# A reciprocal of softplus taken from VectorE and computed as a power on GpSimd, and four small VectorE steps one convolution step earlier

## The chip, the cores and the metric

One core of one Trainium2 chip runs the whole program. The time is device microseconds from one launch to its end. Five engines work side by side, each with its own list of instructions: TensorE (PE), VectorE (DVE), ScalarE (ACT), GpSimd (POOL) and SyncE (SP, which here only starts transfers). Each engine takes its list in order; engines wait for each other by semaphores.

## The reference, cut to what matters

The program is a chain of residual blocks over 256 positions of width 1024: five gated feed-forward layers, one Mamba-2 mixer, one latent-attention mixer and one block with three mixers. The change touches the Mamba-2 mixer alone, and there the step size `dt`:

```python
proj = h @ w_in
z, xbc, dt = proj[..., :2048], proj[..., 2048:2048 + 4096], proj[..., 2048 + 4096:]   # dt: 256 x 32 heads
xbc = silu(causal_depthwise_conv(xbc, conv_w, conv_b))
dt  = softplus(dt + dt_bias)
a   = -exp(a_log)
acs = cumsum(dt * a)                       # the decay between positions
y   = ssd(xs, dt, a, bm, cm) + d_skip * xs # needs dt and acs
```

The kernel computes softplus as max(x, 0) + log(1 + e) with e = exp(-|x|), and log(1 + e) as ln(1 + e) times e / d, with d = (1 + e) - 1 as rounded, plus e where d is zero. The division e / d is the part that is changed.

## The kernel before, in words

All weights stream from HBM in blocks of at most 128 x 2048 numbers through three slots. For each block ACT makes the high part (`whi`, line 319), DVE the low part (`wlo = raw - whi`, line 324, one `TENSOR_TENSOR` with both inputs in SBUF), and PE multiplies with both parts. A slot's `wlo` has to be there before PE starts a block of this stage (`mul_features`, line 426, waits for `lo_done`; its matmuls are lines 431 to 433), so each engine's place in its own list decides when PE can go on.

The stage in question is the Mamba-2 input projection with its convolution. A loop of 16 steps (`NXB = 16`) runs on three engines, each in its own function:

- PE (`ssm_pe`): step i multiplies block `nx + i` into a PSUM bank, 48 matmuls. At step 8 it also transposes rows of `hrow` and waits for that on the semaphore `dta`.
- ACT (`ssm_act`): step i makes `whi` of block `nx + i + 2`, evicts the product of step i into `conv_acc` (line 1106) and applies silu to the one before (line 1111). In steps 1 and 2 it computes e and ln(1 + e) of the small array `hrow`.
- DVE (`ssm_dve`): step i first makes `wlo` of block `nx + i + 2` (`lo_upto`), then adds the other three taps of the convolution (`conv_dve`, line 1120, six instructions). After certain steps it does something for `dt`: `dt_reciprocal` after step 3, `decay_sums` (a product and a running sum) after step 5, `sums_hi` after 7, `sums_lo` after 9, two small copies after 10.
- POOL (`ssm_pool`): `dt_quotient` and `dt_value`, a chain of elementwise operations on `hrow`, 32 partitions (heads) by 256 positions. `own.link` lets each wait for the one before. In the middle it hands `hrow[:, H_Q, :]` to DVE by the semaphore `dq`, DVE replaces it with its reciprocal (line 1226), and POOL goes on.

`decay_sums` waits for the semaphore `dt`, which POOL's last instruction of `dt_value` (line 1339) raises. While DVE waits there, everything behind it in DVE's list waits, the next `wlo` first. All orders are written out by hand; no scheduler moves them.

Of the kernel before, what the change touches and what calls it, by code (L numbers as in the profile page):

```python
# [27 lines left out]
ALU = mybir.AluOpType  # L28
# [4 lines left out]
SEQ = 256  # L33
# [11 lines left out]
D_INNER, SSM_HEADS, SSM_P, SSM_N, SSM_G = 2048, 32, 64, 128, 8  # L45
# [66 lines left out]
def build(nc, x, positions, norm_w, ffn_w_gate, ffn_w_up, ffn_w_down, ssm_w_in, ssm_conv_w,  # L112
# [5 lines left out]
    with ctx:  # L118
        ctx.enter_context(nc.allow_non_contiguous_dma(reason="small tables and narrow columns"))

        def sb(name, shape, dt=FP32, where=ctx, align=32):
            return where.enter_context(nc.sbuf_tensor(name, shape, dt, align_bytes=align))

        def sem(name):
            return ctx.enter_context(nc.semaphore(name))

        def sems(prefix, names):
            return {n: sem(f"{prefix}_{n}") for n in names.split()}
# [113 lines left out]
        neghalf = sb("neghalf", [P, 16])  # L242
# [34 lines left out]
        var = sb("var", [P, NT])  # L277
# [66 lines left out]
        def mul_rows(pe, n, it, k0, nk, width, banks, first, last, Xh=XTh, Xl=XTl, ready=None, part=None):  # L344


            s, part = n % SLOTS, part or range(nk)
            wait_high(pe, n, it)
            for k in part:
                if ready is not None:  # L350
                    pe.wait_ge(*ready(k0 + k))
                sl = slice(k * width, (k + 1) * width)
                for t in range(NT):
                    ts_ = slice(t * P, (t + 1) * P)
                    by_high(pe, banks[t], Xh[:, k0 + k, ts_], Xl[:, k0 + k, ts_], whi[s][:, sl], first and k == 0)
            wait_block(pe, n, it)
            for k in part:
                sl = slice(k * width, (k + 1) * width)
                for t in range(NT):
                    m = pe.matmul(banks[t], Xh[:, k0 + k, t * P:(t + 1) * P], wlo[s][:, sl], start=False,  # L360
                                  stop=last and k == nk - 1)
            if part[-1] == nk - 1:
                m.then_inc(block_used, 1)
            return m
# [341 lines left out]
        def lo_upto(dve, at, n):  # L706
            while at.n <= min(n, NB - 1):
                split_lo(dve, at.n)
                at.n += 1
# [223 lines left out]
        hrow = sb("hrow", [SSM_HEADS, 8, SEQ], where=ssm_ctx)  # L933
        by_rank = aT[0:2 * SSM_HEADS, :, :].rearrange("p a (r n) -> p (a r) n", n=SEQ)
        H_X, H_E, H_LN, H_D, H_Q, H_DT, H_DA, H_ACS = range(8)
# [9 lines left out]
        masked = sb("masked", [P, SEQ], FP32R, where=ssm_ctx)  # L945
# [14 lines left out]
        with ExitStack() as sub:  # L960
            gTh = sb("gTh", [P, D_INNER // P, SEQ], FP32R, where=sub, align=LINE)
            gTl = sb("gTl", [P, D_INNER // P, SEQ], FP32R, where=sub, align=LINE)
        ssm_ctx.close()
        A = sems("ssm", "in xb e dq dt dta dtN coln acc tap silu turned nat z b masked e_done m dx y y_read yz sq var r gs "
                        "gt gh gl")
        NXB = 16
        SEG2 = psD[:, 0, :]
# [5 lines left out]
        def xbc_tiles(i):  # L973

            return (16 + 2 * i, 17 + 2 * i) if i < 8 else (2 * (i - 8), 2 * (i - 8) + 1)

        def ssm_pe(pe):
            nd, nx, nz, no = N["dt"], N["bc"], N["z_rest"], N["ssm_out"]
            def z_steps(slot):

                step = Z_STEPS[slot]
                while step < Z_STEPS[slot + 1]:
# [3 lines left out]
                    if h == 0 and s0 == 0:  # L986
                        pe.wait_ge(*((A["z"], q) if q > 1 else (A["tap"], 14)))
                    mul_rows(pe, nz + k, 0, 4 * h, 4, 512, Z_BANKS, h == 0, h == 1, part=range(s0, s1))
# [6 lines left out]
            for i in range(NXB + 2):  # L995
                if i == NXB:
                    z_steps(0)
                if i == 3:
                    pe.wait_ge(A["z"], 1)
                if 1 <= i < NXB:  # L1000
                    if i >= 3:
                        pe.wait_ge(A["tap"], max(i - 3, 1))
                    mul_features(pe, nx + i, psD[:, FEATURE_BANK[i % 4], :])
                if i == 8:
                    pe.wait_ge(A["dta"], 1)
                    for kind, row in enumerate((H_DT, H_ACS)):
                        for t in range(NT):
                            c = (kind * NT + t) * SSM_HEADS
                            m = pe.transpose(psS[:, c:c + SSM_HEADS], hrow[:, row, t * P:(t + 1) * P],
                                             ident[0:SSM_HEADS, 0:SSM_HEADS])  # L1010
                    m.then_inc(A["dtN"], 1)
                b = i - 10
                if b >= 0:
                    pe.wait_ge(A["silu"], 8 + b + 1)
                    if b >= 2:
# [194 lines left out]
        def ssm_dve(dve, at, own):  # L1210
# [10 lines left out]
                dve.scalar_tensor_tensor(out=hrow[:, H_Q, :], in0=hrow[:, H_X, :], scalar=-1.0, in1=hrow[:, H_X, :],  # L1221
                                         op0=ALU.mult, op1=ALU.max).then_inc(A["xb"], 1)

            def dt_reciprocal():
                dve.wait_ge(A["dq"], 1)
                dve.reciprocal(hrow[:, H_Q, :], hrow[:, H_Q, :]).then_inc(A["dq"], 1)

            def decay_sums():
                dve.wait_ge(A["dt"], 1)
                own.link(dve.tensor_scalar(hrow[:, H_DA, :], hrow[:, H_DT, :], expa[:, 0:1], -1.0, ALU.mult, ALU.mult))  # L1230
# [18 lines left out]
            for i in range(NXB):  # L1249
                lo_upto(dve, at, nx + i + 2)  # L1250
                conv_dve(dve, own, A, i, xbc_tiles(i), ssm_taps)
                if i == 3:
                    dt_reciprocal()
                if i == 5:
                    decay_sums()
                if i == 7:
                    sums_hi()
                if i == 9:
                    sums_lo()
                if i == 12:  # L1260
                    mla_tables_dve(dve, own)
                if i == 10:
                    dve.wait_ge(A["dtN"], 1)
                    dve.tensor_copy(hcol[:, 0, :, :].rearrange("p t h -> p (t h)"), psS[:, 0:NT * H])
                    dve.tensor_scalar(hcol[:, 1, :, :].rearrange("p t h -> p (t h)"), psS[:, NT * H:2 * NT * H], -1.0,
                                      None, ALU.mult).then_inc(A["coln"], 1)
# [10 lines left out]
            for g in range(-1, SSM_G):  # L1277
                gs = slice(g * 256, (g + 1) * 256)
                if g + 1 < SSM_G:
# [3 lines left out]
                    for part, w, k in ((slice(0, HALF), SEQ, slice(0, SEQ)), (slice(HALF, SSM_R * TRI), P, slice(SEQ, TRI))):  # L1283
                        m = dve.tensor_tensor(mix[:, part].rearrange("p (r n) -> p r n", n=w),
                                              decay[:, part].rearrange("p (r n) -> p r n", n=w),
                                              psT[:, k].unsqueeze(1).to_broadcast([P, SSM_R, w]), ALU.mult)
# [3 lines left out]
                if g >= 0:  # L1290
                    dx = dxs[:, g % 2, :, :]
# [6 lines left out]
                if g >= 0:  # L1298
# [4 lines left out]
                    for t in range(NT):  # L1303
                        m = dve.tensor_scalar(zs[:, t, gs], zs[:, t, gs], grstd[:, g, t:t + 1], None, ALU.mult)
# [6 lines left out]
        def ssm_pool(pool, own):  # L1311
            def by_head(g, col):
                return col[:, g * SSM_R:(g + 1) * SSM_R].unsqueeze(2).to_broadcast([P, SSM_R, SSM_P])

            def inputs(g):
                if g >= 2:
                    pool.wait_ge(A["yz"], g - 1)
                x = [xs_nat[:, t, g * 256:(g + 1) * 256].rearrange("p (r n) -> p r n", r=SSM_R) for t in range(NT)]
                for t in range(NT):
                    pool.tensor_tensor(dxs[:, g % 2, t, :].rearrange("p (r n) -> p r n", r=SSM_R), x[t],  # L1320
                                       by_head(g, dskip), ALU.mult)
                for t in range(NT):
                    m = pool.tensor_tensor(x[t], x[t], by_head(g, hcol[:, 0, t, :]), ALU.mult)
                m.then_inc(A["dx"], 1)
            def dt_quotient():
                pool.wait_ge(A["e"], 2)
                own.link(pool.tensor_scalar(hrow[:, H_D, :], hrow[:, H_E, :], 1.0, -1.0, ALU.add, ALU.add))
                pool.tensor_scalar(hrow[:, H_Q, :], hrow[:, H_D, :], 1e-30, None, ALU.max).then_inc(A["dq"], 1)
                pool.wait_ge(A["dq"], 2)
                own.link(pool.tensor_tensor(hrow[:, H_Q, :], hrow[:, H_E, :], hrow[:, H_Q, :], ALU.mult))  # L1330
                own.mark(pool.tensor_scalar(hrow[:, H_D, :], hrow[:, H_D, :], 0.0, None, ALU.is_equal))
                own.link(pool.tensor_scalar(hrow[:, H_X, :], hrow[:, H_X, :], 0.0, None, ALU.max))
                own.link(pool.tensor_tensor(hrow[:, H_D, :], hrow[:, H_D, :], hrow[:, H_E, :], ALU.mult))

            def dt_value():
                pool.wait_ge(A["e"], 3)
                own.link(pool.tensor_tensor(hrow[:, H_Q, :], hrow[:, H_Q, :], hrow[:, H_LN, :], ALU.mult))
                own.link(pool.tensor_tensor(hrow[:, H_Q, :], hrow[:, H_Q, :], hrow[:, H_D, :], ALU.add))
                pool.tensor_tensor(hrow[:, H_DT, :], hrow[:, H_X, :], hrow[:, H_Q, :], ALU.add).then_inc(A["dt"], 1)

            dt_quotient()
            dt_value()
            pool.wait_ge(A["in"], 48)
            pool.wait_ge(A["coln"], 1)
            for g in range(2):
                pool.wait_ge(A["nat"], g + 1)
                inputs(g)
            for g in range(SSM_G):
                pool.wait_ge(A["var"], g + 1)
                pool.tensor_tensor(grstd[:, g, :], gvar[:, g, :], neghalf[:, 0:NT], ALU.pow).then_inc(A["r"], 1)  # L1350
                if g + 2 < SSM_G:
                    pool.wait_ge(A["nat"], g + 3)
                    inputs(g + 2)
# [1296 lines left out]
```

## Time and profile before

| | us |
|---|---|
| median of 3 runs | 1791.44 (1791.3 to 1793.13) |
| the profiled execution | 1791.3 |
| its span, first to last instruction | 1789.6 |
| PE busy | 1743.1 (97% of the span) |
| DVE busy | 1228.4 (69%) |
| ACT busy | 869.7 (49%) |
| POOL busy | 84.1 (5%) |

The span is what the trace's times count from; 1.7 us of the execution lie around it. Busy shares are averages over stages with different limits. A timeline row is one or several like instructions: where it starts, how long they took together, and in brackets how long the engine had stood idle and what released it. PEclk is the granted TensorE clock, 1.00 being 2.4 GHz and 0.50 being 1.2 GHz.

### The profile page before, as it was taken

The numbers are of one execution on the slowest core, as the hardware profiler recorded it, in microseconds if no ns is written. First come the engines' busy times: TensorE is split into PE (matmuls) and PEld (weight loads), VectorE is DVE, ScalarE is ACT, GpSimd is POOL, SyncE is SP. The second block draws the span as 40 slices with busy tenths as digits, with TensorE's granted clock in tenths as the row PEclk, the third lists the DMA queues.
The fourth block names the chain that finished last, engine by engine and source line by source line (L and its number), as shares of the span: only waits on it lengthen the run. The fifth ranks groups of instructions, "written<-read, shape, count | busy, mean of one in ns | idle before, by whom it ended". The sixth has DMA issues, their size and how long they took to land.

```text
span 1789.6 us, 24715 instructions
## 1 busy us (share of the span) xinstructions
PE 1743.1 (97%) x9514; PEld 1499.6 (84%) x9514; DVE 1228.4 (69%) x1412; ACT 869.7 (49%) x1058; POOL 84.1 (5%) x131
## 2 busy tenths in 40 slices
PE   8999999999999999999799999999999999989998
PEld 7888899778888888888678888897887788878887
DVE  6766798565867677667758666885566765567666
ACT  5444576754444444436435444664436643454443
POOL 0000021220000000001100000002000100000000
PEclk9999999989999999999699999999999999999999
DMA  8555465224655465544115555452564454436552
GB/s 265 188 188 188 146 194 181 96 77 136 223 196 189 164 203 192 187 161 171 53 65 188 188 188 204 142 191 107 178 208 141 152 194 149 164 130 212 188 189 93
DMA packets 213392, 298.26 MB, mean 167 GB/s; under 512 B 12421, under 2 KB 168650, under 8 KB 213322
## 3 DMA queue, kind: packets, MB, share of 16 engines
q1 hardware_dynamic: 213258, 297.27, 49.2%
q8 instruction: 47, 0.77, 0.2%
q14 instruction: 23, 0.19, 0.0%
q10 hardware_dynamic: 64, 0.02, 0.0%
HBM read 296.21 MB, written 1.05 MB: 166 GB/s over the span
## 4 chain that ended last, share of the span: by engine, by line
PE 93%; DVE 3%; ACT 2%; issue 1%; POOL 1%; DMA 0%; DVEq 0%; SPq 0%; POOLq 0%; ACTq 0%
PE PS L440 26%; PE PS L446 13%; PE PS L341 12%; PE PS L342 11%; PE PS L396 7%; PE PS L360 4%; PE PS L431 2%; PE PS L433 2%; PE PS L432 2%; PE PS L335 1%; PE PS L337 1%; PE PS L336 1%; PE PS L729 1%; ACT whi L319 0%; PE PS L1058 0%
## 5 line engine op out<-in xcount | busy, mean ns | idle before, releaser
L319 ACT ACTIVATE whi<-raw 128x2048 fp32r<-128x2048 f32 (+3 forms) x283 | 534.3, 1890 | 422.8 <-PE PS L446 311.8
L324 DVE TENSOR_TENSOR wlo<-raw,whi 128x2048 fp32r<-128x2048 f32 (+3 forms) x283 | 638.7, 2260 | 145.5 <-ACT whi L319 144.8
L440 PE MATMUL PS<-XT,whi 128*128 128x512 f32 x2016 | 506.9, 394 | 3.6 <-ACT whi L782 2.5
L440 PEld LDWEIGHTS PS<-XT,whi 128*128 128x128 f32 x2016 | 368.2, 190 | 73.0 <-issue 4.2
L446 PEld LDWEIGHTS PS<-XT,wlo 128*128 128x128 f32 x2016 | 274.6, 191 | 18.9
L446 PE MATMUL PS<-XT,wlo 128*128 128x256 f32 x2016 | 281.3, 283 | 0.0
L342 PE MATMUL PS<-whi,aT 128*128 128x512 f32 x400 | 156.3, 391 | 0.0
L341 PE MATMUL PS<-whi,aT 128*128 128x512 f32 x400 | 156.2, 390 | 0.0
L341 PE MATMUL PS<-whi,XT 128*128 128x512 f32 (+2 forms) x320 | 125.2, 393 | 0.1
L342 PE MATMUL PS<-whi,XT 128*128 128x512 f32 (+2 forms) x320 | 122.1, 383 | 0.0
L624 ACT ACTIVATE aT<-ff_a 128x512 fp32r<-128x512 f32 x50 | 31.6, 631 | 172.3 <-PE PS L396 162.9
L669 DVE TENSOR_REDUCE ff_a<-PS 128x512 f32<-128x1024 f32 x55 | 67.3, 1223 | 64.6 <-PE PS L446 64.6
L431 PE MATMUL PS<-XT,whi 128*128 128x256 f32 x352 | 100.2, 285 | 0.1
L433 PE MATMUL PS<-XT,wlo 128*128 128x256 f32 x352 | 99.6, 283 | 0.0
L432 PE MATMUL PS<-XT,whi 128*128 128x256 f32 x352 | 99.6, 283 | 0.0
L396 PE MATMUL PS<-wlo,aT 128*128 128x512 f32 x400 | 98.8, 389 | 0.0
L658 DVE TENSOR_REDUCE ff_s<-PS 128x512 f32<-128x1024 f32 x55 | 67.3, 1224 | 39.1 <-PE PS L446 32.4
L677 DVE TENSOR_TENSOR aT<-ff_a,aT 128x512 fp32r<-128x512 f32 x50 | 34.6, 691 | 84.3 <-ACT aT L624 84.3
L396 PEld LDWEIGHTS PS<-wlo,aT 128*128 128x128 f32 x400 | 75.1, 188 | 15.6
L342 PEld LDWEIGHTS PS<-whi,aT 128*128 128x128 f32 x400 | 75.3, 188 | 14.4
L341 PEld LDWEIGHTS PS<-whi,aT 128*128 128x128 f32 x400 | 75.3, 188 | 14.1
L360 PE MATMUL PS<-wlo,XT 128*128 128x512 f32 (+2 forms) x320 | 78.6, 382 | 0.0
(434 smaller groups left out, 2268.5 us busy)
## 6 DMA issues: line engine op xcount, KB each, us to landing
raw<-in_w_in SPq DMA_DIRECT2D x112, 512.0 KB, 4.3
raw<-in_ffn_w_up SPq DMA_DIRECT2D x88, 512.0 KB, 4.2
raw<-in_ffn_w_down SPq DMA_DIRECT2D x88, 512.0 KB, 4.1
raw<-in_ffn_w_gate SPq DMA_DIRECT2D x87, 512.0 KB, 4.2
raw<-in_ssm_w_in SPq DMA_DIRECT2D x48, 512.0 KB, 4.4
raw<-in_w_ffn_in SPq DMA_DIRECT2D x44, 512.0 KB, 4.2
raw<-in_w_ffn_out SPq DMA_DIRECT2D x22, 512.0 KB, 3.9
raw<-in_ssm_w_out SPq DMA_DIRECT2D x16, 512.0 KB, 4.0
```

Of the source, the lines that this page charges most:

```text
L319: act.activation(whi[s][:, 0:size], raw[s][:, 0:size], ACT.Copy).then_inc(hi_done, 1)
L324: dve.tensor_tensor(wlo[s][:, 0:size], raw[s][:, 0:size], whi[s][:, 0:size].bitcast(FP32), ALU.subtract).then_inc(lo_done, 1)
L341: pe.matmul(o, lh, rh, start=start, stop=False)
L342: pe.matmul(o, ll, rh, start=False, stop=False)
L360: m = pe.matmul(banks[t], Xh[:, k0 + k, t * P:(t + 1) * P], wlo[s][:, sl], start=False, stop=last and k == nk - 1)
L396: m = pe.matmul(bank(t, c), lefts[k][0](t), wlo[s][:, sl], start=False, stop=last and k == 1)
L431: pe.matmul(o, whi[s][:, sl], XTh[:, k, :], start=(k == 0), stop=False)
L432: pe.matmul(o, whi[s][:, sl], XTl[:, k, :], start=False, stop=False)
L433: m = pe.matmul(o, wlo[s][:, sl], XTh[:, k, :], start=False, stop=(k == KD - 1))
L440: return pe.matmul(o, whi[n % SLOTS][:, sl], XT[:, k, :, :].rearrange("p a n -> p (a n)"), start=(k == 0), stop=False)
L446: return pe.matmul(o[:, 0:SEQ], wlo[n % SLOTS][:, sl], XTh[:, k, :], start=False, stop=(k == KD - 1))
L658: dve.tensor_reduce(out=ff_s[:, :, :], in_=halves_of(gate), axis=AX.X, op=ALU.add)\
```

## The change

The semaphore `dq` and DVE's `dt_reciprocal` go. POOL no longer stops in the middle of `dt_quotient`: it raises `hrow[:, H_Q, :]` to the power -0.5 with a new instruction over 32 x 256 elements (the exponent is one column of the constant tile `neghalf`, read 256 times), squares the result, and continues as before. On DVE the four steps that follow `dt` come one convolution step earlier: `decay_sums` after step 4, `sums_hi` after 6, `sums_lo` after 8, the two copies after 9.

```diff
-            def dt_reciprocal():
-                dve.wait_ge(A["dq"], 1)
-                dve.reciprocal(hrow[:, H_Q, :], hrow[:, H_Q, :]).then_inc(A["dq"], 1)
-
...
                 conv_dve(dve, own, A, i, xbc_tiles(i), ssm_taps)
-                if i == 3:
-                    dt_reciprocal()
-                if i == 5:
+                if i == 4:
                     decay_sums()
-                if i == 7:
+                if i == 6:
                     sums_hi()
-                if i == 9:
+                if i == 8:
                     sums_lo()
                 if i == 12:
                     mla_tables_dve(dve, own)
-                if i == 10:
+                if i == 9:
                     dve.wait_ge(A["dtN"], 1)
...
             def dt_quotient():
                 pool.wait_ge(A["e"], 2)
                 own.link(pool.tensor_scalar(hrow[:, H_D, :], hrow[:, H_E, :], 1.0, -1.0, ALU.add, ALU.add))
-                pool.tensor_scalar(hrow[:, H_Q, :], hrow[:, H_D, :], 1e-30, None, ALU.max).then_inc(A["dq"], 1)
-                pool.wait_ge(A["dq"], 2)
+                own.link(pool.tensor_scalar(hrow[:, H_Q, :], hrow[:, H_D, :], 1e-30, None, ALU.max))
+                own.link(pool.tensor_tensor(hrow[:, H_Q, :], hrow[:, H_Q, :],
+                                            neghalf[0:SSM_HEADS, 0:1].to_broadcast([SSM_HEADS, SEQ]), ALU.pow))
+                own.link(pool.tensor_tensor(hrow[:, H_Q, :], hrow[:, H_Q, :], hrow[:, H_Q, :], ALU.mult))
                 own.link(pool.tensor_tensor(hrow[:, H_Q, :], hrow[:, H_E, :], hrow[:, H_Q, :], ALU.mult))
```

POOL's list at this place before, from the last norm ahead of the mixer to the end of `dt_value`:

```order
L870 TENSOR_TENSOR rstd<-var,neghalf 128x2 x2
L1327 TENSOR_SCALAR hrow<-hrow 32x256
L1328 TENSOR_SCALAR hrow<-hrow 32x256
L1330 TENSOR_TENSOR hrow<-hrow 32x256
L1331 TENSOR_SCALAR hrow<-hrow 32x256
L1332 TENSOR_SCALAR hrow<-hrow 32x256
L1333 TENSOR_TENSOR hrow<-hrow 32x256
L1337 TENSOR_TENSOR hrow<-hrow 32x256
L1338 TENSOR_TENSOR hrow<-hrow 32x256
L1339 TENSOR_TENSOR hrow<-hrow 32x256
```

The same place of POOL's list in the changed kernel (its line numbers are four to six lower for the same code):

```order
L870 TENSOR_TENSOR rstd<-var,neghalf 128x2 x2
L1321 TENSOR_SCALAR hrow<-hrow 32x256
L1322 TENSOR_SCALAR hrow<-hrow 32x256
L1323 TENSOR_TENSOR hrow<-hrow,neghalf 32x256
L1325 TENSOR_TENSOR hrow<-hrow 32x256
L1326 TENSOR_TENSOR hrow<-hrow 32x256
L1327 TENSOR_SCALAR hrow<-hrow 32x256
L1328 TENSOR_SCALAR hrow<-hrow 32x256
L1329 TENSOR_TENSOR hrow<-hrow 32x256
L1333 TENSOR_TENSOR hrow<-hrow 32x256
L1334 TENSOR_TENSOR hrow<-hrow 32x256
L1335 TENSOR_TENSOR hrow<-hrow 32x256
```

Two instructions are new, the power (L1323 of the changed kernel) and the square (L1325); between L1322 and L1323 there is no wait for DVE any more. Next DVE's list before, from the reciprocal after step 3 to the first `wlo` behind `decay_sums`:

```order
L1226 RECIPROCAL hrow<-hrow 32x256
L324 TENSOR_TENSOR wlo<-raw,whi 128x2048
L1120 SCALAR_TENSOR_TENSOR conv_acc<-PS,cols,conv_acc 128x255 x2
L1120 SCALAR_TENSOR_TENSOR conv_acc<-PS,cols,conv_acc 128x254 x2
L1120 SCALAR_TENSOR_TENSOR conv_acc<-PS,cols,conv_acc 128x253 x2
L324 TENSOR_TENSOR wlo<-raw,whi 128x2048
L1120 SCALAR_TENSOR_TENSOR conv_acc<-PS,cols,conv_acc 128x255 x2
L1120 SCALAR_TENSOR_TENSOR conv_acc<-PS,cols,conv_acc 128x254 x2
L1120 SCALAR_TENSOR_TENSOR conv_acc<-PS,cols,conv_acc 128x253 x2
L1230 TENSOR_SCALAR hrow<-hrow,expa 32x256
L1231 SCALAR_TENSOR_TENSOR hrow<-ones,hrow 32x256
L324 TENSOR_TENSOR wlo<-raw,whi 128x2048
```

DVE's list in the changed kernel, from the `wlo` of step 4 on:

```order
L324 TENSOR_TENSOR wlo<-raw,whi 128x2048
L1120 SCALAR_TENSOR_TENSOR conv_acc<-PS,cols,conv_acc 128x255 x2
L1120 SCALAR_TENSOR_TENSOR conv_acc<-PS,cols,conv_acc 128x254 x2
L1120 SCALAR_TENSOR_TENSOR conv_acc<-PS,cols,conv_acc 128x253 x2
L1226 TENSOR_SCALAR hrow<-hrow,expa 32x256
L1227 SCALAR_TENSOR_TENSOR hrow<-ones,hrow 32x256
L324 TENSOR_TENSOR wlo<-raw,whi 128x2048
```

The reciprocal is gone, and the product and the running sum of `decay_sums` (L1230 and L1231 before, L1226 and L1227 now) stand one `wlo` and six convolution instructions earlier. The lists of PE, ACT and SP are as they were.

## Rows read from the trace of the kernel before

**Rows 1.** The page's chain of waits, shares of the span by engine.
```profile
PE 93%; DVE 3%; ACT 2%; issue 1%; POOL 1%; DMA 0%; DVEq 0%; SPq 0%; POOLq 0%; ACTq 0%
```

**Rows 2.** Waits of PE from 200 to 420: us, times, longest.
```profile
PE PS L1058 <- DVE dxs L1293: 2.0, 1, 2.0
```

**Rows 3.** Timeline of POOL around the change: start, us, instruction, idle before.
```profile
224.56 1.08 POOL L1327 TENSOR_SCALAR hrow<-hrow 32x256 f32<-32x256 f32 x1 [23.05 <-ACT hrow L1147]
225.72 2.89 POOL L1328 TENSOR_SCALAR hrow<-hrow 32x256 f32<-32x256 f32 x1
242.24 2.65 POOL L1330 TENSOR_TENSOR hrow<-hrow 32x256 f32<-32x256 f32 x1 [13.63 <-DVE hrow L1226]
244.98 0.85 POOL L1331 TENSOR_SCALAR hrow<-hrow 32x256 f32<-32x256 f32 x1
...
246.73 0.73 POOL L1333 TENSOR_TENSOR hrow<-hrow 32x256 f32<-32x256 f32 x1
247.54 2.67 POOL L1337 TENSOR_TENSOR hrow<-hrow 32x256 f32<-32x256 f32 x1
...
251.09 0.73 POOL L1339 TENSOR_TENSOR hrow<-hrow 32x256 f32<-32x256 f32 x1
```

**Rows 4.** Timeline of DVE over the same stretch.
```profile
225.62 2.28 DVE L324 TENSOR_TENSOR wlo<-raw,whi 128x2048 fp32r<-128x2048 f32 x1
...
230.41 2.28 DVE L324 TENSOR_TENSOR wlo<-raw,whi 128x2048 fp32r<-128x2048 f32 x1
...
240.43 1.73 DVE L1226 RECIPROCAL hrow<-hrow 32x256 f32<-32x256 f32 x1
...
244.23 2.66 DVE L1120 SCALAR_TENSOR_TENSOR conv_acc<-PS,cols,conv_acc 128x255 f32<-128x255 f32 x6
246.81 2.81 DVE L324 TENSOR_TENSOR wlo<-raw,whi 128x2048 fp32r<-128x2048 f32 x1
...
252.12 0.33 DVE L1230 TENSOR_SCALAR hrow<-hrow,expa 32x256 f32<-32x256 f32 x1
252.49 0.68 DVE L1231 TENSOR_TENSOR_SCAN hrow<-ones,hrow 32x256 f32<-32x256 f32 x1
...
289.57 2.69 DVE L1120 SCALAR_TENSOR_TENSOR conv_acc<-PS,cols,conv_acc 128x255 f32<-128x255 f32 x6 [1.13 <-ACT conv_acc L1106]
```

**Rows 5.** Timeline of ACT: two evictions released by PE.
```profile
240.98 1.02 ACT L1106 ACTIVATE conv_acc<-PS,cols 128x256 f32<-128x256 f32 x2 [2.17 <-PE PS L433]
...
246.74 1.02 ACT L1106 ACTIVATE conv_acc<-PS,cols 128x256 f32<-128x256 f32 x2 [2.42 <-PE PS L433]
```

**Rows 6.** Groups of POOL by line and shape: busy us, mean ns.
```profile
L1320 POOL TENSOR_TENSOR dxs<-xs_nat,dskip 128x256 f32<-128x256 f32 x16 | 9.8, 634 | 34.4 <-ACT xs_nat L1207 34.4
...
L870 POOL TENSOR_TENSOR rstd<-var,neghalf 128x2 f32<-128x2 f32 x8 | 5.6, 704 | 893.3 <-DVE var L808 893.3
...
L2196 POOL TENSOR_TENSOR post_rstd<-var,neghalf 128x1 f32<-128x1 f32 x4 | 2.2, 548 | 255.2 <-DVE var L2180 255.2
...
L1796 POOL TENSOR_TENSOR mrs<-mvar,neghalf 128x4 f32<-128x4 f32 x1 | 1.0, 1009 | 7.6 <-DVE mvar L1669 7.6
```

**Rows 7.** Who waited for instructions that read neghalf: us, times.
```profile
  DVE cn L1672: 1.1, 1
  DVE cn L1648: 0.8, 1
```

**Rows 8.** Stretches of 5 us: PE, PEld, DVE, ACT, POOL busy, then PEclk.
```profile
855.00:860.00 5.00, 1.91 (x8) 1.45 (x8) 4.86 (x10) 0.00 (x0) 0.99 (x1) 0.50 0.00 0
860.00:865.00 5.00, 4.07 (x20) 3.47 (x20) 4.08 (x11) 1.28 (x3) 0.00 (x0) 0.55 0.00 0
865.00:870.00 5.00, 4.10 (x30) 2.82 (x28) 1.41 (x4) 4.52 (x8) 0.00 (x0) 1.00 0.00 0
...
875.00:880.00 5.00, 5.00 (x20) 4.32 (x20) 3.80 (x8) 2.76 (x6) 0.00 (x0) 0.50 0.00 0
...
890.00:895.00 5.00, 4.70 (x20) 4.19 (x20) 3.69 (x9) 2.02 (x8) 0.00 (x0) 0.50 0.25 68
```

More of the change, by code:

```diff
@@ L963, in build @@
         ssm_ctx.close()
-        A = sems("ssm", "in xb e dq dt dta dtN coln acc tap silu turned nat z b masked e_done m dx y y_read yz sq var r gs "
+        A = sems("ssm", "in xb e dt dta dtN coln acc tap silu turned nat z b masked e_done m dx y y_read yz sq var r gs "
                         "gt gh gl")
```

## The prediction

> **What bounds the kernel now.** I read the chain of waits first. PE makes up 93% of the work that ended last [rows 1], so an edit on DVE or POOL counts only where it lets PE start earlier or makes it stand. Then PE's own waits around the change: the largest between 200 and 420 us is one of 2.0 us, in the scores' last step behind this stage [rows 2]; in the convolution loop, 218 to 314 us, the list has none of PE. In this loop PE needs 5.76 us for a block: ACT's two evictions that PE releases start at 240.98 and 246.74 [rows 5]. They belong to steps 4 and 5, so PE began step 4 at 240.98 - 5.76 = 235.2. POOL's timeline shows the `dt` chain: it runs until 228.6, stands 13.6 us until DVE's reciprocal has come, and goes on from 242.24 to 251.82 [rows 3]. DVE's timeline shows the list in which the reciprocal stood (1.73 us at 240.43) and that DVE is close behind PE [rows 4].
>
> **What is removed: the reciprocal and POOL's stand of 13.6 us.** The reciprocal is 1.73 us of DVE in a stage where PE waits for nobody, so it buys nothing there. Could the lead reach a later wait? At 289.57 DVE stood idle 1.13 us until ACT had evicted PE's product [rows 4]; whatever lead DVE has is given back at such places, since it is then tied to PE. Value 0; the bounds are -1.7 us (all of it reaches PE) and 0. POOL's stand goes too, but what follows from that hangs on what POOL now does in its place.
>
> **What is added: a power and a square over 32 x 256.** The square is an elementwise product like L1333, 0.73 us [rows 3], and a wait before it of 0.08 (246.73 + 0.73 to 247.54). The power has no instruction of its size in this trace. Its nearest rows are the powers with `neghalf`: 548 ns for one column, 704 for two (most of those, too), 1009 for four, all on 128 partitions [rows 6]. That is (1009 - 548) / 3 = 154 ns for each further column, and 548 - 154 = 394 ns that every one pays. DVE's waits for the results agree, 0.8 us for two columns and 1.1 for four [rows 7], so it is not only a way in which the spans are drawn. What does the number of partitions do? A product over 32 x 256 takes 0.73 us (L1333), one over 128 x 256 takes 0.63 (L1320 [rows 6]): a quarter of the partitions brings no discount, the columns alone count. Then
>
> 394 + 256 x 154 = 39,800 ns, 39.8 us.
>
> The other end is an ordinary product of that shape, 0.73 us [rows 3]: a power that costs by the column only while it is short. A straight line through three points, where the slope from one to two columns (156 ns) and from two to four (152) are alike, speaks for the upper end, and I take 39.8; both ends stay in the range.
>
> The GpSimd page of the Trainium skill (GPSIMD Engine Reference, section 3.1, the side-by-side accounting) puts an elementwise instruction with two inputs at about 2.6 cycles an element at 1.2 GHz; as an estimate from that page 256 columns are 256 x 2.6 / 1.2 = 0.55 us and a dispatch. The product's row agrees with that, the power's rows do not: by the page's figure nothing would be late, by the rows 35 us are.
>
> **When the power starts.** Nothing before it changes. L1328 begins at 225.72 and ends at 228.61 [rows 3], so the power runs from 228.7 to 228.7 + 39.8 = 268.5.
>
> **Who is behind it, first: the next `wlo`.** The rows show that POOL and DVE's L324 shut each other out. L1328 takes 2.89 us where such an instruction has 0.85 (L1331), and ends 0.7 us after the L324 that began at 225.62 and ended at 227.90; L1330 and L1337, 2.65 and 2.67 us where L1333 has 0.73, do so behind the next ones [rows 3, 4]. And the other way round: the L324 at 246.81 takes 2.81 instead of 2.28 us; L1333 was under way and ended at 247.46, and 249.62 is 2.16 us after that. So L324 waits until a running POOL instruction is done. The reciprocal and the convolution (L1120, which reads PSUM and one SBUF tile) ran beside POOL at their usual length.
>
> The Trainium skill (SBUF — State Buffer, the section on SBUF's two separate sides) says that the port pair which VectorE and GpSimd share is an exclusive lock held for the full instruction, also against a VectorE instruction with two SBUF inputs. By that rule the L324 behind the power stands for all of it; by a sharing of the port it would only run longer. The rows above agree with the lock, on instructions of under 1 us; none here is long.
>
> DVE asks for the `wlo` of block 4 at 230.41 [rows 4]. In the changed kernel it gets it at 268.5 and has it 2.2 us later, at 270.7. PE's step 4 needs it and would have begun at 235.2:
>
> 270.7 - 235.2 = 35.5 us of standing.
>
> **Second: `decay_sums`, now after step 4.** From the power's end POOL has the square (0.8) and then what took from 242.24 to 251.82, 9.6 us: `dt` is there at 268.5 + 10.4 = 278.9, a little later if more of it falls on L324s. DVE restarts at 268.5: L324 2.2, steps 2 and 3 with 2.6 and 2.2 each time, so at 278 it has block 6. Step 4's eviction needs PE's step 4 (270.7 + 5.8 = 276.5, and 3 us more if PE is slow then), so DVE ends that convolution at 280 to 284 and finds `dt` there. Behind `decay_sums` (0.33 + 0.68) block 7 is done by 288 at the latest; PE wants it at 270.7 + 3 x 5.76 = 288 or later. So the second wait costs 0, at most 2. The three other moved steps follow it at the same distance as before and wait for nothing new.
>
> **Third: the clock after the stand.** PE stood for some us around 855 in this trace, and its granted clock fell to 0.50 (1.2 GHz). After PE had gone on, with 8 matmuls in the 5 us to 860, it stood at 0.55 over 860 to 865 and at 1.00 from 865 on [rows 8]. Taking about 6.5 us of work at half speed, that is 3.2 us lost. Between 875 and 895, in attention, it was 0.50 for 20 us (the first and last of four rows [rows 8]), which would be 10 us: upper bound 10, lower bound 0, value 3.2, as the loop here is dense matmuls like those up to 850.
>
> **Sum**, against the profiled execution: 1791.3 + 35.5 + 3.2 + 0 (reciprocal) + 0 (second wait) = 1830.0. The median of the runs, 1791.44, is within 0.2 us of that execution, so 1830 stands for both. In short form the price is (power - 4.3 us) + clock: 4.3 us is what the loop can bear before PE stands.
>
> **Rivals.**
>
> *The lock doesn't hold for the whole power.* DVE then goes on to step 4's end (about 245.2, the reciprocal being gone) and waits there for `dt` until 268.5 + 10.4 = 278.9. Block 7 is done at 278.9 + 0.1 + 1.0 + 2.2 = 282.2; PE wanted it at 235.2 + 3 x 5.76 = 252.5. PE stands 29.7 us, with the clock 33: 1824. For it: no POOL instruction longer than 3 us is in the trace to show how it holds the port. Against it: L324 waited for L1333 to its very end.
>
> *A wide power costs like any product* (0.73 us, up to the 4.3 us that the loop bears). Then `dt` is there at about 240, before DVE asks at 245, PE never stands, and the time stays: 1791.4, at best 1790 should some lead reach PE. For it: the three rows of powers are all tiny, and POOL's products are cheap at 256 columns. Against it: three points on a line.
>
> *Something between*, say half the price for each column because only 32 partitions have work, or a loop that gets better when long: power 20 us, stand 15.7, clock 3.2, so 1810.
>
> *A dearer power* (numbers near 1e-30 or other than the near-one variances of the small powers, or PE slow for 10 us): 1837 to 1845.
>
> **How the numbers follow.** The line with the lock 66%; without the lock 12%; something between 6%; dearer 7%; as cheap as a product 9%. The first one's own range is 1827 to 1836. From 1820 to 1838 holds the first, the second and part of the dearer: about 8 in 10. A difference of 0.2%, 3.6 us, is about what can be told from no change here. Slower: the first four, 90%. Of the cheap case nearly all falls within 0.2%: same 8%, faster 2%, since not even the whole reciprocal, 1.7 us, would be 0.2%.
>
> **What would show it.** In the changed kernel's profile: POOL's L1323 with about 39.8 us from 228.7; an L324 on DVE that begins near 230.4 and takes 40 us, or stands that long before it; PE idle from 235.2 to about 270.7 with that `wlo` as its releaser; a granted clock under 1.00 for some 6 us behind it; the `dt` instruction ending near 279 to 281 with DVE not waiting for it. Were L324 back at 2.28 us beside the power and DVE idle before L1226, the second case holds. A power of a few us and no idle PE would make the prediction wrong altogether; a PE that stands but later makes it up would too, and I see no slack that could do that, at 97% busy.

## The result and the profile after

The changed kernel takes 1821.62 us (median of 4 runs, 1820.53 to 1822.68), the kernel before 1791.37 in the same session: ratio 1.0163, 95% interval 1.015 to 1.0176. The 1830 forecast was 8 us too high, inside the range of 1820 to 1838. The profiled execution has a span of 1818.9 us against 1789.6, 29.3 us more, and the rest of this section says where they lie.

The page's chain of waits of the changed kernel, by engine and by line; PE had 93% before [rows 1]:

```profile
PE 84%; issue 5%; POOL 4%; DVE 3%; ACT 2%; DMA 1%; SPq 0%; DVEq 0%; POOLq 0%; ACTq 0%
PE PS L440 25%; PE PS L446 13%; PE PS L341 11%; PE PS L342 11%; PE PS L396 7%; PE PS L360 3%; POOL hrow L1323 2%; PE PS L431 1%; PE PS L432 1%; PE PS L433 1%; PE PS L335 1%; PE PS L337 1%; PE PS L336 1%; PE PS L729 1%; ACT whi L319 1%
```

POOL now has 4% of the chain, and one line of it, L1323, has 2%. Its timeline, where [rows 3] stood before:

```profile
225.94 2.89 POOL L1322 TENSOR_SCALAR hrow<-hrow 32x256 f32<-32x256 f32 x1
228.91 41.15 POOL L1323 TENSOR_TENSOR hrow<-hrow,neghalf 32x256 f32<-32x256 f32 x1
270.14 0.60 POOL L1325 TENSOR_TENSOR hrow<-hrow 32x256 f32<-32x256 f32 x1
...
273.38 0.71 POOL L1329 TENSOR_TENSOR hrow<-hrow 32x256 f32<-32x256 f32 x1
...
275.76 0.71 POOL L1335 TENSOR_TENSOR hrow<-hrow 32x256 f32<-32x256 f32 x1
```

The power is the only instruction that is new in size: 41.15 us from 228.91. The square behind it is 0.60. From the power's end at 270.06 to the last row's end at 276.47 the chain takes 6.4 us.

DVE's timeline over the same stretch, to be read beside [rows 4]:

```profile
230.63 2.28 DVE L324 TENSOR_TENSOR wlo<-raw,whi 128x2048 fp32r<-128x2048 f32 x1
...
235.84 2.29 DVE L324 TENSOR_TENSOR wlo<-raw,whi 128x2048 fp32r<-128x2048 f32 x1 [0.33 <-ACT whi L319]
...
240.65 2.28 DVE L324 TENSOR_TENSOR wlo<-raw,whi 128x2048 fp32r<-128x2048 f32 x1
242.84 2.68 DVE L1120 SCALAR_TENSOR_TENSOR conv_acc<-PS,cols,conv_acc 128x255 f32<-128x255 f32 x6
276.51 0.34 DVE L1226 TENSOR_SCALAR hrow<-hrow,expa 32x256 f32<-32x256 f32 x1 [30.99 <-POOL hrow L1335]
276.88 0.68 DVE L1227 TENSOR_TENSOR_SCAN hrow<-ones,hrow 32x256 f32<-32x256 f32 x1
277.49 2.25 DVE L324 TENSOR_TENSOR wlo<-raw,whi 128x2048 fp32r<-128x2048 f32 x1
```

Three `wlo` instructions (L324) start while the power runs, and each takes its usual 2.28 or 2.29 us. DVE goes on to the end of step 4 and stands 31.0 us ahead of `decay_sums`, until POOL's L1335 has ended. Waits of PE from 200 to 420 us, where [rows 2] had 2.0 us as the largest:

```profile
PE PS L431 <- DVE wlo L324: 27.2, 1, 27.2
PE PS L1058 <- DVE dxs L1287: 2.0, 1, 2.0
```

PE stands 27.2 us, at its step 7, for the `wlo` that DVE makes after `decay_sums`. ACT's evictions, which PE releases, give the same from the other side (compare [rows 5]):

```profile
246.93 1.02 ACT L1106 ACTIVATE conv_acc<-PS,cols 128x256 f32<-128x256 f32 x2 [2.42 <-PE PS L433]
...
252.69 1.02 ACT L1106 ACTIVATE conv_acc<-PS,cols 128x256 f32<-128x256 f32 x2 [2.42 <-PE PS L433]
...
287.99 1.03 ACT L1106 ACTIVATE conv_acc<-PS,cols 128x256 f32<-128x256 f32 x2 [3.18 <-PE PS L433]
...
293.75 1.02 ACT L1106 ACTIVATE conv_acc<-PS,cols 128x256 f32<-128x256 f32 x2 [2.41 <-PE PS L433]
```

The evictions of steps 5 and 6 are 5.76 us apart, those of steps 7 and 8 also, and those of 6 and 7 are 35.30: 5.76 of work, 27.2 of standing, and 2.3 that are left over. Stretches of 5 us (busy us of PE, PEld, DVE, ACT, POOL, then the granted clock) say what these 2.3 us are:

```profile
255.00:260.00 5.00, 0.00 (x0) 0.00 (x0) 0.00 (x0) 0.00 (x0) 5.00 (x1) 0.73 0.00 0
260.00:265.00 5.00, 0.00 (x0) 0.00 (x0) 0.00 (x0) 0.00 (x0) 5.00 (x1) 0.50 0.00 0
...
275.00:280.00 5.00, 0.11 (x1) 0.14 (x1) 3.46 (x4) 0.00 (x0) 1.39 (x2) 0.50 0.00 0
280.00:285.00 5.00, 5.00 (x25) 5.00 (x26) 4.93 (x9) 2.44 (x2) 0.00 (x0) 0.54 0.70 211
285.00:290.00 5.00, 5.00 (x44) 5.00 (x43) 4.93 (x10) 2.01 (x4) 0.00 (x0) 1.00 0.70 212
```

The clock is down from about 257 on, and over 280 to 285, when PE works again, its mean is still 0.54: about 4.6 us of work at 1.2 GHz, which is 2.3 us lost. So 27.2 + 2.3 = 29.5 us, against a span longer by 29.3. Behind the stage little is given back or added: the first `mix` of the scores starts at 349.27 here and at 319.54 before, 29.7 us apart, and up to the end of the span this distance stays within about 1 us.

### The profile page after: what moved, and what is told of

Same layout as the page of the kernel before. It is cut to its first block, busy times and chain, and to the rows that moved or that the text cites. A ratio compares the mean times of both kernels' runs of the same rounds, so it can differ in the third digit from the quotient of the medians.

```text
span 1818.9 us, 24716 instructions
## 1 busy us (share of the span) xinstructions
PE 1743.5 (96%) x9514; PEld 1500.3 (82%) x9514; DVE 1226.6 (67%) x1411; ACT 869.9 (48%) x1058; POOL 121.9 (7%) x133
## 4 chain that ended last, share of the span: by engine, by line
PE 84%; issue 5%; POOL 4%; DVE 3%; ACT 2%; DMA 1%; SPq 0%; DVEq 0%; POOLq 0%; ACTq 0%
PE PS L440 25%; PE PS L446 13%; PE PS L341 11%; PE PS L342 11%; PE PS L396 7%; PE PS L360 3%; POOL hrow L1323 2%; PE PS L431 1%; PE PS L432 1%; PE PS L433 1%; PE PS L335 1%; PE PS L337 1%; PE PS L336 1%; PE PS L729 1%; ACT whi L319 1%
## 5 line engine op out<-in xcount | busy, mean ns | idle before, releaser
L324 DVE TENSOR_TENSOR wlo<-raw,whi 128x2048 fp32r<-128x2048 f32 (+3 forms) x283 | 638.4, 2259 | 146.6 <-ACT whi L319 146.1
L440 PEld LDWEIGHTS PS<-XT,whi 128*128 128x128 f32 x2016 | 368.2, 190 | 72.5 <-issue 3.6
L431 PE MATMUL PS<-XT,whi 128*128 128x256 f32 x352 | 101.3, 288 | 27.4 <-DVE wlo L324 27.2
L431 PEld LDWEIGHTS PS<-XT,whi 128*128 128x128 f32 x352 | 68.6, 195 | 27.8 <-issue 27.7
```

The costliest lines, as they stand in the source:

```text
L324: dve.tensor_tensor(wlo[s][:, 0:size], raw[s][:, 0:size], whi[s][:, 0:size].bitcast(FP32), ALU.subtract).then_inc(lo_done, 1)
L431: pe.matmul(o, whi[s][:, sl], XTh[:, k, :], start=(k == 0), stop=False)
L440: return pe.matmul(o, whi[n % SLOTS][:, sl], XT[:, k, :, :].rearrange("p a n -> p (a n)"), start=(k == 0), stop=False)
```

## The experiments

All are compared with the kernel before in the same session, 1791.0 to 1791.3 us.

**1. Only the place of the question moved back.** The power stays; `decay_sums` and the three others stand where they were before.

```diff
-                if i == 4:
+                if i == 5:
                     decay_sums()
```

(and 6 to 7, 8 to 9, 9 to 10 for the others)

> The changed kernel (power on GpSimd), but VectorE's steps for dt where they were before: decay_sums after step 5 instead of 4, and the three others one step later too. Theory A (the whole loss is VectorE standing at decay_sums for dt, which the power delays to 276.5 us, and PE running out of blocks behind it): VectorE has made one more block before it stands, so PE gives out one step, 5.8 us, later and stands 27.2 - 5.8 = 21.4 us; the clock's loss stays; 1821.6 - 5.8 = 1815.9 us. Rival B (the power takes the SBUF port or otherwise slows VectorE, whatever VectorE waits for): the place of decay_sums makes little difference, 1820 to 1822 us.

Measured: 1813.77 us, ratio 1.0128 (1.0111 to 1.0144). PE's waits in its profile:

```profile
PE PS L431 <- DVE wlo L324: 21.4, 1, 21.4
```

21.4 us, 5.8 less, as theory A had it; the time is 2 us under its figure, within the interval. By the evictions of steps 7 and 8, 29.48 us apart, the stage lost 29.48 - 5.76 = 23.7 us, the wait and again 2.3 for the clock. Where VectorE asks decides how long PE stands. B falls.

**2. Everything that needs `dt` behind the power.**

```diff
-                if i == 4:
+                if i == 10:
                     decay_sums()
-                if i == 6:
+                if i == 11:
                     sums_hi()
-                if i == 8:
+                if i == 13:
                     sums_lo()
...
-                if i == 9:
+                if i == 14:
                     dve.wait_ge(A["dtN"], 1)
...
-                if i == 8:
+                if i == 13:
                     pe.wait_ge(A["dta"], 1)
```

> The changed kernel, but everything that needs dt comes after the power: decay_sums after step 10, sums_hi after 11, sums_lo after 13, the two copies after 14, and PE's four transposes at step 13 instead of 8. Theory A: the power, 41 us or a little more, lies beside work that doesn't need it; PE doesn't stand; 1791.4 us, within 1 us. Rival B (the power slows VectorE or PE by sharing the port): 1795 us or more, with wlo instructions (L324) beside the power longer than 2.28 us. Rival C (without the reciprocal VectorE gets ahead and PE gains from it): 1789.7 us.

Measured: 1791.41 us, ratio 1.0002 (0.9993 to 1.0012). The power's row on POOL, and two of the L324 on DVE that run beside it:

```profile
228.42 41.15 POOL L1323 TENSOR_TENSOR hrow<-hrow,neghalf 32x256 f32<-32x256 f32 x1
```

```profile
230.14 2.28 DVE L324 TENSOR_TENSOR wlo<-raw,whi 128x2048 fp32r<-128x2048 f32 x1
...
267.55 2.28 DVE L324 TENSOR_TENSOR wlo<-raw,whi 128x2048 fp32r<-128x2048 f32 x1
```

Eight L324 start beside the power, from 230.14 to 267.55, each 2.28 or 2.29 us, and the power is 41.15 us as in the changed kernel, where only three did. PE has no wait in the loop. So neither slows the other here, B falls, and so does C: without the reciprocal nothing is gained. The loss is the wait and the clock behind it; the power's 41 us cost nothing where nobody asks for them. This version is equal to the kernel before, not better.

**3. The order alone.** The kernel before with its reciprocal, `decay_sums` after step 4 and the three others a step earlier too.

```diff
-                if i == 5:
+                if i == 4:
                     decay_sums()
```

> The kernel before, reciprocal on VectorE and no power, with only the four steps for dt moved one convolution step earlier. Theory A: dt is there at 251.8 us as before, VectorE asks for it at 246.9, stands 5 us, and has the next block's wlo at 251.9 + 1.0 + 2.2 = 255.1 where PE wants it at 252.5: PE stands 2.6 us, 1793.6 us. Rival: the loop has more slack than I read from it, the move costs nothing and the time is 1791.0 us.

Measured: 1793.55 us, ratio 1.0012 (1.0003 to 1.0021). The wait is there, but smaller than expected:

```profile
PE PS L431 <- DVE wlo L324: 0.9, 1, 0.9
```

```profile
247.34 0.73 POOL L1337 TENSOR_TENSOR hrow<-hrow 32x256 f32<-32x256 f32 x1
...
248.96 0.73 POOL L1339 TENSOR_TENSOR hrow<-hrow 32x256 f32<-32x256 f32 x1
```

The L1337 that took 2.67 us before [rows 3], since an L324 ran beside it, takes 0.73: DVE stands and has none running. So `dt` comes at 249.7 and not at 251.8, and PE stands 0.9 us. The move by itself costs about 1 us in the profile and 0.5 to 3.8 us by the interval. Beside the power the same move costs more: experiment 1 has 5.8 us less of standing than the changed kernel.

**4 and 5. PE kept at work while it would stand.** The changed kernel with matmuls on PE ahead of step 7 whose results nobody uses; 200 of them, then 226. If the 2.3 us are the clock's, they should come back.

```diff
+                if i == 7:
+                    for _ in range(200):
+                        pe.matmul(psS[:, 256:512], XTh[:, 0, 0:P], XTh[:, 1, :], start=True, stop=True)
                 if 1 <= i < NXB:
```

> The changed kernel with 200 extra matmuls of 256 columns on PE ahead of step 7, where it stands; their results are used by nothing. They take 200 x 0.12 = 24 us of the 27.2 us. Theory A: the stand is as long as before, only PE's granted clock no longer falls to 0.50 behind it; the step behind the stand took 2.3 us more than 5.76 for that, so 1821.6 - 2.3 = 1819.3 us. Rival: the 2.3 us are not the clock but blocks or evictions that come late after the stand; then the time stays at 1821.6 us.

Measured: 1819.07 us, ratio 1.0157 (1.014 to 1.0174). The time is at theory A's figure, but what it was to come from did not happen: PE was idle for the last 3.3 us, the granted clock still fell, and the evictions of steps 6 and 7 are 34.72 us apart, only 0.6 less than in the changed kernel. So this run settled nothing. The stretch behind the stand:

```profile
275.00:280.00 5.00, 1.75 (x15) 1.57 (x14) 3.83 (x5) 0.00 (x0) 1.03 (x2) 1.00 0.00 0
280.00:285.00 5.00, 5.00 (x32) 5.00 (x31) 4.89 (x9) 2.43 (x2) 0.00 (x0) 0.66 0.67 210
```

> The changed kernel with 226 extra matmuls on PE ahead of step 7 (27.1 us, where 200 left PE idle for 3.3 us and the granted clock still fell to about half behind it). Theory A: PE is idle for under 0.5 us, the clock stays at 1.00, and step 7 takes its 5.76 us behind the stand, 2.2 us less than in the changed kernel: 1819.4 us. Rival: no difference from the changed kernel, 1821.6 us.

Measured: 1818.33 us, ratio 1.0149 (1.0134 to 1.0165). Here PE was idle for 0.2 us and the same stretch reads:

```profile
275.00:280.00 5.00, 4.77 (x41) 4.60 (x40) 4.13 (x6) 0.00 (x0) 0.72 (x1) 1.00 0.00 0
280.00:285.00 5.00, 5.00 (x44) 5.00 (x43) 4.93 (x8) 2.44 (x2) 0.00 (x0) 1.00 0.70 215
```

```profile
251.89 1.02 ACT L1109 ACTIVATE conv_acc<-PS,cols 128x256 f32<-128x256 f32 x2 [2.42 <-PE PS L433]
...
285.22 1.02 ACT L1109 ACTIVATE conv_acc<-PS,cols 128x256 f32<-128x256 f32 x2 [1.10 <-PE PS L433]
```

The clock stays at 1.00, and the evictions of steps 6 and 7 are 33.33 us apart where they were 35.30: 2.0 us come back, the clock's part. The intervals of the two ratios overlap, so the whole-kernel times alone would not show it; the spacing inside the profiles does.

**6 and 7. The power over fewer columns.** The changed kernel, power over the first 128 or 64 of 256 columns. The other columns keep d itself, so these two kernels don't compute the reference's `dt`; they are for the time alone.

```diff
-                own.link(pool.tensor_tensor(hrow[:, H_Q, :], hrow[:, H_Q, :],
-                                            neghalf[0:SSM_HEADS, 0:1].to_broadcast([SSM_HEADS, SEQ]), ALU.pow))
+                own.link(pool.tensor_tensor(hrow[:, H_Q, 0:P], hrow[:, H_Q, 0:P],
+                                            neghalf[0:SSM_HEADS, 0:1].to_broadcast([SSM_HEADS, P]), ALU.pow))
```

> The changed kernel with the power over the first 128 of the 256 columns only (the others keep d itself). Theory A: the power takes 20.4 to 20.9 us instead of 41.15, dt comes 20.5 us earlier, and PE stands 27.2 - 20.5 = 6.7 us; with some 1 to 2 us lost to the clock: 1791.0 + 6.7 + 1.5 = 1799 us. Rival B (the wide power has a fixed part, so half the columns don't halve it): 1805 us or more. Rival C (the shift isn't the power's length but the chain behind it): 1821 us.

Measured: 1801.36 us, ratio 1.0054 (1.0039 to 1.0069). The power and PE's wait:

```profile
228.26 20.75 POOL L1323 TENSOR_TENSOR hrow<-hrow,neghalf 32x128 f32<-32x128 f32 x1
```

```profile
PE PS L431 <- DVE wlo L324: 6.9, 1, 6.9
```

20.75 us and 6.9 us: 20.4 less of power are 20.3 less of standing. The evictions of steps 6 and 7 are 14.25 us apart, 5.76 + 6.9 + 1.6 for the clock, so the loop accounts for 1791.3 + 8.5 = 1799.8; the measured time is 1.5 us more, which the interval (1798.3 to 1803.7) can't tell from it. In the profiled execution the shift against the kernel before is 8 us at the first `mix` of the scores and 10.4 at the end of the span; what came in between is not shown.

> The changed kernel with the power over the first 64 of the 256 columns only (the others keep d itself). Theory A: the power takes 10.5 us, 30.6 less than in the changed kernel, more than the 27.2 us that PE stands there: dt is ready about when VectorE asks, PE doesn't stand, 1791.2 us. Rival B (the new square and the earlier place of decay_sums cost something by themselves): 1793 us or more.

Measured: 1791.14 us, ratio 0.9999 (0.9989 to 1.0008). The power takes 10.54 us, DVE stands 2.2 us for `dt` and PE not at all:

```profile
247.10 0.34 DVE L1226 TENSOR_SCALAR hrow<-hrow,expa 32x256 f32<-32x256 f32 x1 [2.22 <-POOL hrow L1335]
```

The loop bears some 14 us of power (41.15 - 27.2) before PE stands. The three lengths 10.54, 20.75 and 41.15 us lie on a line of 159 ns a column, and beyond those 14 us PE's standing grows with the power one for one. With a power this short, the square and the rest of the change cost nothing that can be told (interval 0.9989 to 1.0008), though experiment 3 had a small cost for the move.

**8. What a power costs, and whom it shuts out.** Probes on GpSimd, on spare memory, in its idle time of the second feed-forward layer.

```diff
             norm_pool(pool, 2)
...
+            def pw(p, n, e):
+                own.link(pool.tensor_tensor(zm_[0:p, 512:512 + n], zs_[0:p, 0:n], e, ALU.pow))
+            pw(32, 16, nh[0:32].to_broadcast([32, 16]))
...
+            pw(32, 256, nh[0:32].to_broadcast([32, 256]))
+            pw(128, 64, nh[:].to_broadcast([128, 64]))
+            pw(128, 64, zm_[:, 0:64])
+            own.link(pool.tensor_tensor(zm_[:, 512:1536], zs_[:, 0:1024], zs_[:, 0:1024], ALU.mult))
...
             norm_pool(pool, 3)
```

(`nh` is `neghalf`, `zs_` holds 1.5 and `zm_[:, 0:64]` the exponent -0.5; powers over 64 and 128 columns stand between the first and the fourth, and the product is there six times.)

> The kernel before, with probes on GpSimd while it has nothing to do in the second feed-forward layer, on spare memory: powers with the broadcast exponent over 32x16, 32x64, 32x128, 32x256 and 128x64, one over 128x64 with a full tile of exponents, and six products over 128x1024. A price by the column (394 ns + 154 ns each): 2.9, 10.3, 20.1, 39.8, 10.3 and 10.3 us. If partitions count, 128x64 costs up to four times 32x64; if the broadcast costs, the full tile is cheaper. A product over 1024 columns about 2 us. On the port: if any GpSimd instruction shuts VectorE's L324 out for its whole length, an L324 that begins under a power ends behind it; if the power leaves the port free between its columns, L324 beside a power keeps 2.28 us and each adds some tenths of a us to the power, while an L324 that meets a product waits for the product's end. The run's time stays within 1 us of 1791.4 in the second case, and is tens of us longer in the first.

Measured: 1790.91 us. Groups of POOL by shape (busy us, mean ns, idle before):

```profile
L2547 POOL TENSOR_TENSOR zs<-zs,neghalf 32x256 f32<-32x256 f32 x1 | 42.7, 42691 | 0.1
L2547 POOL TENSOR_TENSOR zs<-zs,neghalf 32x128 f32<-32x128 f32 x1 | 21.2, 21224 | 0.1
...
L2547 POOL TENSOR_TENSOR zs<-zs 128x64 f32<-128x64 f32 x1 | 10.6, 10552 | 0.1
L2547 POOL TENSOR_TENSOR zs<-zs,neghalf 128x64 f32<-128x64 f32 x1 | 10.5, 10520 | 0.1
```

128 partitions cost what 32 do (the power over 64 columns took 10.54 us on 32 partitions in experiment 7), and a full tile of exponents what a broadcast column does. The power of 256 columns began under a running L324 and waited 1.7 us for it, which leaves 41.0. The power of 128 columns shows that the two can touch: an L324 that began 0.57 us after it took 0.2 us more than usual, and the power 21.2 us where it had 20.75 in experiment 6.

```profile
458.00 21.22 POOL L2547 TENSOR_TENSOR zs<-zs,neghalf 32x128 f32<-32x128 f32 x1
```

```profile
458.57 2.49 DVE L324 TENSOR_TENSOR wlo<-raw,whi 128x2048 fp32r<-128x2048 f32 x1
```

Now the products, with the L324 that meet them:

```profile
545.28 2.22 POOL L2555 TENSOR_TENSOR zs<-zs 128x1024 f32<-128x1024 f32 x1
547.58 3.82 POOL L2556 TENSOR_TENSOR zs<-zs 128x1024 f32<-128x1024 f32 x1
```

```profile
489.71 2.29 DVE L324 TENSOR_TENSOR wlo<-raw,whi 128x2048 fp32r<-128x2048 f32 x1
...
545.67 3.98 DVE L324 TENSOR_TENSOR wlo<-raw,whi 128x2048 fp32r<-128x2048 f32 x1
```

The L324 at 489.71 runs under the power of 256 columns at its usual length. The one at 545.67 meets a product 0.4 us old, is stretched to 3.98 us and ends 2.15 us after the product; the product behind it waits in turn (3.82 us, where the one that met no L324 took 1.90). All three L324 that began under a product took 3.98 us. So a product over 1024 columns shuts L324 out to its end or nearly so, a power doesn't.

**9. Which numbers, and which GpSimd instructions.** Probes in the same place: powers over 64 columns of four different values, eight products with a constant over 1024 columns, five memsets, 24 powers over 8 columns.

```diff
             norm_pool(pool, 2)
...
+            pw(0, 64)
+            pw(1024, 64)
+            pw(1088, 64)
+            pw(1152, 64)
+            for _ in range(8):
+                own.link(pool.tensor_scalar(zm_[:, 512:1536], zs_[:, 0:1024], 2.0, None, ALU.mult))
+            for _ in range(5):
+                own.link(pool.memset(zm_[:, 0:2048], 0.0))
+            for _ in range(24):
+                pw(0, 8)
             norm_pool(pool, 3)
```

(`pw(o, n)` is here a power over n columns from column o on, where 1.5, 1.0, 0.001 and 1e-30 stand.)

> The kernel before with other probes on GpSimd in its idle time in the second feed-forward layer, all on 128 partitions of spare memory: powers over 64 columns of 1.5, 1.0, 0.001 and 1e-30; eight products with a constant over 1024 columns (one input read); five memsets over 2048 columns (nothing read); 24 powers over 8 columns (1.6 us each) back to back. If the power's price depends on the numbers, the four differ from 10.5 us by tenths of a us or more; if not, they agree within 0.1 us. On the port: theory P (what counts is how closely a GpSimd instruction follows itself on the port, and a power uses it for short moments): L324 keeps 2.28 us beside the powers except for some tenths where one starts, and is stretched to the end of a constant product; memsets, which read nothing, leave it alone. Rival Q (only GpSimd instructions that read two tensors without a power shut it out): L324 is not stretched beside the constant products either. Of the short powers, those that start under an L324 wait for its end: 1.6 us becomes up to 3.8.

Measured: 1791.66 us. The four values took 10.59, 12.14, 11.02 and 10.52 us; the second and the third began while an L324 ran, 1.77 and 0.64 us before its end. Without that, 10.4 us are left for each, so the four values (1.5, 1.0, 0.001 and 1e-30) differ by 0.2 us at most. Two L324 beside products with a constant, and the products, each on its engine's timeline:

```profile
498.23 2.28 DVE L324 TENSOR_TENSOR wlo<-raw,whi 128x2048 fp32r<-128x2048 f32 x1
...
503.36 3.04 DVE L324 TENSOR_TENSOR wlo<-raw,whi 128x2048 fp32r<-128x2048 f32 x1 [1.11 <-ACT whi L319]
```

```profile
496.72 2.77 POOL L2555 TENSOR_SCALAR zs<-zs 128x1024 f32<-128x1024 f32 x1
```

```profile
503.22 2.77 POOL L2555 TENSOR_SCALAR zs<-zs 128x1024 f32<-128x1024 f32 x1
```

The L324 that comes 1.5 us into a product of 2.77 us is not held at all; the one that comes 0.14 us in is held 0.75 us, far less than to the end. Theory P expected it stretched to the product's end, Q not stretched at all: both fall. A memset and an L324 ran beside each other untouched: the memset that began at 521.77, under an L324, took the 1.81 us of the others, and that L324 2.29. The short powers took 1.64 us, and up to 3.2 where they began under an L324; the L324 that began under a short power took 2.29 to 2.31.

## Why the prediction came out as it did

- **What bounds the loop, and that the reciprocal buys nothing**: held. Experiment 2 has no reciprocal and no new wait, and is at 1.0002.
- **The price of the power**: 39.8 us from the line through one, two and four columns; measured 41.15. The slope was mis-sized, 154 ns where wide powers have 159 (experiments 6 to 8). That 32 partitions give no discount held. The Trainium skill's GPSIMD Engine Reference (section 3.1) with its 2.6 cycles an element, an estimate of 0.55 us, is some 75 times under the row; it agrees with the product's row only.
- **Who is behind it, first: the next `wlo`**: this step failed. The prediction let the L324 at 230.4 stand until the power's end, and PE with it 35.5 us from step 4 on. In the trace after, it took 2.28 us at 230.63, and PE went on to step 7. What failed is the passage from the product L1333, where waiting to the end is seen, to a power. It is the kind of instruction and not its length alone: in experiment 9 powers of 1.64 us didn't hold L324 either, while in experiment 8 products of about 2 us did. The Trainium skill (SBUF — State Buffer, the section on SBUF's two separate sides) says that the lock is held for the whole instruction; the traces bear that out for products of two tensors, in [rows 3, 4] and in experiment 8, and not for the power, nor fully for a product with a constant. Had the L324 been held, the stand with the measured power would have been 35.5 + 1.35 = 36.9 us and the time, with the measured 2.3 for the clock, 1830.6; the runs have 1821.6.
- **Second: `decay_sums`**: the prediction said that it finds `dt` ready and costs 0 to 2 us. It costs all of the 27.2 us. That is what the first rival, the lock not holding, had said (29.7 us, 1824 us in all, 12%), and this rival is what happened. Its own working is off by two terms: the power is 1.35 us longer, and the chain behind it 6.4 us rather than 10.4, since it was copied from a trace in which two of its instructions waited for an L324, and a standing DVE runs none; experiment 3 shows the same effect on L1337. 29.7 + 1.35 - 4.0 = 27.05.
- **Third: the clock**: 3.2 us forecast, 2.3 in the trace, and 2.0 came back in experiment 5.
- **The slack**: "4.3 us is what the loop can bear" went with the lock. It is about 14 us (experiments 6 and 7), and 5.8 us more with `decay_sums` at its old place (experiment 1). So of the 27.2 us of standing 5.8 come from the earlier place, a part that the prediction doesn't price by itself.
- **The side and the range**: slower with 90%, and 1821.6 is inside 1820 to 1838 only because the range reached to that rival; the likeliest case's own range, 1827 to 1836, missed. That the forecast of 1830 lies only 8 us off is luck: on the wrong path, too, PE's standing is the power's length less a slack (4.3 us there, about 14 in the runs), only for another reason and at another step.

Left open is what in a GpSimd instruction makes VectorE wait. Products of two tensors held it to their end or nearly so, a product with a constant only within its first us, powers by 0.2 us at most, memsets not at all. No run here separates what in these instructions does it.

## What to carry to other kernels

Before work is moved to an idle engine, find its price at its real width, by a line through the narrow rows if need be, and the moment from which the bottleneck engine would have to stand for the result: the price beyond that moment is the loss, and before it is free. Here a power of 41 us cost nothing or 30 us, depending on where the waits for its result stood in the lists of VectorE and TensorE. A hand-over that stands idle for 14 us on an engine with nothing else to do is no cost, and removing it no gain.

When a duration is copied from a trace to forecast another, ask what it contains: waits for an instruction that will not be running then (the 10.4 us that became 6.4), or an exclusion seen only on another kind of instruction.

## What the runs showed of the hardware

- A power on GpSimd costs about 0.35 us and 159 ns for each column, on 32 and on 128 partitions alike, with a broadcast or a full exponent, and within 0.2 us (at 64 columns) for the bases 1.5, 1.0, 0.001 and 1e-30 (experiments 6 to 9). A product over 256 columns costs 0.73 us, so the power is some 56 times dearer.
- A GpSimd product, power or other instruction with an input, if it starts while VectorE's two-tensor subtraction (L324) runs, waits for its end in every case looked at: a power of 8 columns took up to 3.21 us instead of 1.64. A memset didn't wait (1.81 us). The other way round it depends on the instruction: L324 took 3.98 us from inside a product of two tensors, 3.04 or 2.28 from inside a product with a constant, 2.28 to 2.49 from inside a power.
- Over 280 to 285 us, from 0.1 to 0.8 us behind PE's restart, the granted clock was 0.66 after a stand of 3.3 us, 0.54 after one of 27.2 us and 1.00 after one of 0.2 us (experiments 4 and 5, and the changed kernel).
